# Product 0 of the last stage made at the end of the scan, six weight blocks loaded ahead, constants waited for where they are read

### What is the reference?

```python
def mixer_block(x, s_ssm, s_ssm_conv, s_gdn, s_gdn_conv, segments,
                norm_w, w_in, ssm_conv_w, ssm_conv_b, ssm_dt_bias, ssm_a_log, ssm_d, ssm_norm_w,
                gdn_conv_w, gdn_dt_bias, gdn_a_log, gdn_norm_w, w_ssm_out, w_gdn_out, w_o):
    f32 = jnp.float32
    ...
    y_ssm = y_ssm.reshape(bsz, L, D_INNER) * jax.nn.silu(z.astype(f32))
    y_ssm = rmsnorm(y_ssm.reshape(bsz, L, SSM_GROUPS, D_INNER // SSM_GROUPS),
                    ssm_norm_w.reshape(SSM_GROUPS, D_INNER // SSM_GROUPS))
    y_ssm = y_ssm.reshape(bsz, L, D_INNER).astype(x.dtype) @ w_ssm_out
    y_gdn = rmsnorm(y_gdn, gdn_norm_w) * jax.nn.silu(gate.reshape(bsz, L, GDN_HEADS, GDN_DV).astype(f32))
    y_gdn = y_gdn.reshape(bsz, L, GDN_HEADS * GDN_DV).astype(x.dtype) @ w_gdn_out
    merged = jax.nn.sigmoid(mg_ssm) * y_ssm + jax.nn.sigmoid(mg_gdn) * y_gdn
    x = x + merged @ w_o
    return x, hs.astype(x.dtype), new_ssm_conv, S.astype(x.dtype), new_gdn_conv

def conv_ffn(x, s_conv, norm_w, w_up, conv_w, conv_b, w_down):
    h = rmsnorm(x, norm_w)
    gt, up = split_cols(h @ w_up, (D_FF, D_FF))
    gt, new_conv = causal_dwconv(gt, s_conv, conv_w)
    return x + (jax.nn.silu(gt + conv_b) * up) @ w_down, new_conv
```

### What was edited?

`tail_w` grows from two to six blocks and holds units 0 to 5 by the end of the scan, in four transfers issued where one was. The output products change their order: the SSM products of channel blocks 0 and 1 come first, then their two gated delta products, then blocks 2 and 3, so that the six blocks loaded early are those of products 0 to 3. The PSUM tensor of the scan is shared with the tail. Product 0 (units 0 and 1) is made in bank 2 of it by TensorE after the last state update of the scan and before the last transposes of the scan (`turn_out`); the tail begins with product 1, and product `i` uses bank `(i + 2) % 6`. The tail has 28 rotating buffers where it had 16. Its constants are issued after unit 31 (before: after unit 5), `x` after unit 23 (before: after unit 5), the gates after unit 8 (before: after unit 3); they have two semaphores, and engines wait for them where they first read them.

```diff
--- before.py
+++ after.py
@@ -1675,7 +1675,7 @@
                         pool.tensor_tensor(mats[n % 2][0:c, l, :, :], AT[0:c, :, :], bmid(lev[0:c, l, :], HH), ALU.mult).then_inc(p_mat, 1)
 
 
-def scan_phase(nc, d, tab, con, scratch, sums, own, S0, h0, first_chunk, tail_w, outputs_written):
+def scan_phase(nc, d, tab, con, scratch, sums, own, S0, h0, first_chunk, tail_w, ps, used, outputs_written):
 
 
 
@@ -1722,13 +1722,9 @@
 
             return own[:, first:first + n, OWN_AT[r]:OWN_AT[r] + c]
 
-        ps = ctx.enter_context(nc.psum_tensor(f"{tag}_ps", [P, 8, 512], F32))
-
         def bank(n, m, w):
 
             return ps[:, n, 0:m * w].rearrange("p (m w) -> p m w", w=w)
-
-
 
         def both(which, pair, l, m=c):
 
@@ -1777,7 +1773,7 @@
         nl = levels - 1
         loaded, sums_in = Loads(nc, f"{tag}_loaded", len(cd)), Loads(nc, f"{tag}_sums_in", len(cd))
         consts_in = Loads(nc, f"{tag}_consts_in", 1, 3)
-        next_in = Loads(nc, f"{tag}_next_in", 1)
+        next_in = Loads(nc, f"{tag}_next_in", 3, 2)
         run_in = Loads(nc, f"{tag}_run_in", 1, 2)
         zeroed, eps_set, sel_copied = E("zeroed"), E("eps_set"), E("sel_copied")
 
@@ -1861,7 +1857,10 @@
             sp.dma_start(S_run[:, 0, :, :].rearrange("p h v -> p (h v)"), d["gdn_old"]).then_inc(run_in.sems[0], 16)
             load(2)
 
-            sp.dma_start(tail_w[:, :, :, :], d["w_out"][0, :, 0:2 * KD, :].rearrange("p (a k) n -> p a k n", a=2)).then_inc(next_in.sems[0], 16)
+            for m in range(2):
+                sp.dma_start(tail_w[:, 2 * m:2 * m + 2, :, :], d["w_out"][m, :, 0:2 * KD, :].rearrange("p (a k) n -> p a k n", a=2)).then_inc(next_in.sems[0], 16)
+            for m in range(2):
+                sp.dma_start(tail_w[:, 4 + m, :, :], d["w_out"][m, :, 2 * KD:3 * KD, :]).then_inc(next_in.sems[m + 1], 16)
             store_h(0, NFULL - 2)
 
             sp.wait_ge(m_inter.sem, m_inter.at(NFULL - 2))
@@ -1872,6 +1871,8 @@
             store_S(1, NFULL - 1)
             sp.wait_ge(outputs_written, OUTPUTS["running_gdn"])
             sp.wait_ge(next_in.sems[0], next_in.at(0))
+            for m in range(2):
+                sp.wait_ge(next_in.sems[m + 1], 16)
 
         @block.tensor
         def _(pe):
@@ -2144,6 +2145,12 @@
             k_in(0, 0)
             q_sizes(0)
             chunks(pe, body)
+            pe.wait_ge(v_ys.sem, v_ys.at(last_round))
+            pe.wait_ge(v_S1.sem, v_S1.at(last_round))
+            pe.wait_ge(next_in.sems[0], next_in.at(0))
+            for part in range(2):
+                full_product(pe, ps[:, EARLY_BANK, 0:NTAIL], tail_w[:, part, :, :],
+                             own[:, OZ + KD * part:OZ + KD * part + KD, DEAD:NOWN], part == 0, part == 1).then_inc(used, 1)
             pe.wait_ge(a_on.sem, a_on.at(last_round))
             pe.wait_ge(v_o2.sem, v_o2.at(last_round))
             turn_out(last_round)
@@ -2584,12 +2591,20 @@
             chunks(pool, body)
 
 
-def tail_phase(nc, d, ones, own, gates, first_w, outputs_written):
+EARLY_UNITS, EARLY_BANK = 6, 2
+
+
+def out_product(i):
+    four, one = divmod(i, 4)
+    return 2 * four + one % 2, one // 2
+
+
+def tail_phase(nc, d, ones, own, gates, first_w, ps, used, outputs_written):
 
     N, ND = NTAIL, NTAIL - HALO
     NY = ZT + OT
     UW = N + HALO
-    RAW, BANKS, FIRST = 16, 6, 2
+    RAW, BANKS, FIRST = 28, 6, EARLY_UNITS
 
     OUT, WO, UP, DOWN = 0, 2 * KD, 3 * KD, 3 * KD + 2 * FT
     NPROD = 4 * KD + 2 * FT
@@ -2598,7 +2613,7 @@
     for i in range(NPROD):
         unit_first.append(len(units))
         if i < WO:
-            m, y = divmod(i, 2)
+            m, y = out_product(i)
             units += [("w_out", m, 2 * KD if y else KD * part, KD, i, part == 0, y == 1 or part == 1) for part in range(1 if y else 2)]
         elif i < UP:
             units.append(("w_o", i - WO, 0, KD, i, True, True))
@@ -2620,23 +2635,25 @@
         w = [first_w[:, i] for i in range(FIRST)] + [sb(f"t_w{i}", [P, KD, P]) for i in range(FIRST, RAW)]
         cw, cb, old, new = sb("t_cw", [P, FT, W3]), sb("t_cb", [P, FT]), sb("t_old", [P, FT, HALO]), sb("t_new", [P, FT, 2 * HALO])
         U, Y, V = sb("t_U", [P, 2, UW]), sb("t_Y", [P, 2, N]), sb("t_V", [P, FT, ND])
-        ps = ctx.enter_context(nc.psum_tensor("t_ps", [P, BANKS, 512], F32))
-        nps = ctx.enter_context(nc.psum_tensor("t_nps", [P, 2, 512], F32))
+        nps = ps[:, BANKS:BANKS + 2, :]
 
         def sem(name):
             return nc.alloc_semaphore(f"t_{name}")
 
         w_in = [sem(f"w_in{i}") for i in range(RAW)]
-        gates_in, x_in, consts_in = sem("gates_in"), sem("x_in"), sem("consts_in")
-        used, evacuated, merged_done = sem("used"), sem("evacuated"), sem("merged_done")
+        gates_in, x_in, norms_in, taps_in = sem("gates_in"), sem("x_in"), sem("norms_in"), sem("taps_in")
+        evacuated, merged_done = sem("evacuated"), sem("merged_done")
         squared, summed, ln_done, rstd_done, scaled, eps_set = (sem(n) for n in (
             "squared", "summed", "ln_done", "rstd_done", "scaled", "eps_set"))
         staged, old_put, first_tap, taps, silu, v_done, new_got = (sem(n) for n in (
             "staged", "old_put", "first_tap", "taps", "silu", "v_done", "new_got"))
         block = ctx.enter_context(nc.Block())
 
+        def bank_of(i):
+            return (i + EARLY_BANK) % BANKS
+
         def place(i):
-            return ps[:, i % BANKS, 0:ND if i >= DOWN else N]
+            return ps[:, bank_of(i), 0:ND if i >= DOWN else N]
 
         def evacuated_before(i):
 
@@ -2657,17 +2674,20 @@
                     sp.wait_ge(used, s - RAW + 1)
                 sp.dma_start(w[s % RAW][:, 0:n, :], d[name][m, :, k:k + n, :]).then_inc(w_in[s % RAW], 16)
 
-            load(FIRST)
-            load(FIRST + 1)
+            for s in range(FIRST, FIRST + 3):
+                load(s)
             sp.dma_start(mg[:, :, :], gates).then_inc(gates_in, 16)
-            for s in range(FIRST + 2, FIRST + 4):
+            for s in range(FIRST + 3, 3 * KD):
                 load(s)
             sp.dma_start(x[:, :, :], d["x"][:, :, T - N:T]).then_inc(x_in, 16)
-            for place_, name in ((nw, "norm_ffn"), (nf, "norm_f"), (cb, "ffn_b")):
-                sp.dma_start(place_[:, :], d[name]).then_inc(consts_in, 16)
+            for s in range(3 * KD, 4 * KD):
+                load(s)
+            for place_, name in ((nw, "norm_ffn"), (nf, "norm_f")):
+                sp.dma_start(place_[:, :], d[name]).then_inc(norms_in, 16)
             for place_, name in ((cw, "ffn_w"), (old, "ffn_old")):
-                sp.dma_start(place_[:, :, :], d[name]).then_inc(consts_in, 16)
-            for s in range(FIRST + 4, NU):
+                sp.dma_start(place_[:, :, :], d[name]).then_inc(taps_in, 16)
+            sp.dma_start(cb[:, :], d["ffn_b"]).then_inc(taps_in, 16)
+            for s in range(4 * KD, NU):
                 load(s)
             sp.wait_ge(new_got, FT)
             sp.dma_start(d["ffn_new"], new[:, :, :]).then_inc(outputs_written, 16)
@@ -2684,7 +2704,7 @@
                 pe.wait_ge(squared, t + 1)
                 pe.matmul(nps[:, rnd, 0:n], ones[:, :], sq[:, t % 2, 0:n], start=(m == 0), stop=(m == KD - 1)).then_inc(summed, 1)
 
-            for i in range(NPROD):
+            for i in range(1, NPROD):
                 bank_free(pe, i)
                 if i == WO:
                     pe.wait_ge(merged_done, KD)
@@ -2739,8 +2759,8 @@
                 if p >= 2:
                     act.wait_ge(taps, (W3 - 1) * (p - 1))
                     act.wait_ge(new_got, p - 1)
-                act.activation(U[:, s, 0:NQ], ps[:, i % BANKS, 0:NQ], ACT.Copy)
-                act.activation(U[:, s, UW - TS:UW], ps[:, i % BANKS, NQ:N], ACT.Copy).then_inc(staged, 1)
+                act.activation(U[:, s, 0:NQ], ps[:, bank_of(i), 0:NQ], ACT.Copy)
+                act.activation(U[:, s, UW - TS:UW], ps[:, bank_of(i), NQ:N], ACT.Copy).then_inc(staged, 1)
                 act.wait_ge(staged, p + 1)
                 act.wait_ge(old_put, p + 1)
                 if p >= 2:
@@ -2752,8 +2772,9 @@
                 act.activation(Y[:, p % 2, :], Y[:, p % 2, :], ACT.Silu).then_inc(silu, 1)
 
             act.preload_act_table_set("natural_log_exp_and_others")
-            act.wait_ge(consts_in, 80)
             for i in range(NPROD):
+                if i == UP:
+                    act.wait_ge(taps_in, 48)
                 if i == DOWN:
                     act.preload_act_table_set("natural_log_exp_and_others")
                 if i == UP:
@@ -2812,13 +2833,14 @@
                 i, s = UP + 2 * p + 1, p % 2
                 product_ready(dve, i)
                 dve.wait_ge(silu, p + 1)
-                dve.tensor_tensor(V[:, p, 0:OWN], Y[:, s, 0:OWN], ps[:, i % BANKS, HALO:NQ], ALU.mult)
-                dve.tensor_tensor(V[:, p, OWN:ND], Y[:, s, NQ:N], ps[:, i % BANKS, NQ:N], ALU.mult).then_inc(v_done, 1)
```

(14 more changed lines are left out.)

### What did one profiled run look like?

How to read it: one execution, slowest core, us unless ns; L and a number is a source line. 1 busy time by engine, 2 the same in 40 slices (tenths; PEclk the granted TensorE clock), 3 DMA queues, 4 the chain that set the end, 5 groups by cost and what they waited for, 6 DMA issues and landing times. The chain is left out here.

```text
span 1220.5 us, 23527 instructions; the slowest of 8 cores (1202.1 to 1220.5 us)
## 1 busy us (share of the span) xinstructions
PE 1096.4 (90%) x8821; PEld 1029.9 (84%) x8821; DVE 747.4 (61%) x1588; ACT 498.7 (41%) x1156; POOL 357.4 (29%) x418
## 2 busy tenths in 40 slices
PE   3589999999999987899699999997999977989996
PEld 2579999999999987789588888885787857989996
DVE  4888888847888763731477777765887870123211
ACT  3545555535555534543344344434364530023310
POOL 1154555525555511600422221122332400001100
PEclk9799999999999997899799999997988897999998
DMA  6013333342333358979433222302031017998870
GB/s 186 10 38 111 97 114 97 115 105 77 112 111 103 107 161 248 321 234 252 122 79 79 63 51 64 70 2 63 2 80 71 18 53 252 327 329 289 280 237 19
DMA packets 98772, 157.05 MB, mean 129 GB/s; under 512 B 22765, under 2 KB 63213, under 8 KB 97893
## 3 DMA queue, kind: packets, MB, share of 16 engines
q1 hardware_dynamic: 98661, 155.55, 42.4%
HBM read 131.00 MB, written 24.53 MB: 127 GB/s over the span
## 5 line engine op out<-in xcount | busy, mean ns | idle before, releaser
L447 PE MATMUL pps<-h_hi,pwh 128*128 128x262 f32 x1008 | 289.4, 287 | 19.9 <-DVE pwl L654 10.1
L447 PE MATMUL pps<-h_lo,pwh 128*128 128x262 f32 x1008 | 288.2, 286 | 0.0
L447 PE MATMUL pps<-h_hi,pwl 128*128 128x262 f32 x1008 | 288.1, 286 | 0.0
L447 PEld LDWEIGHTS pps<-h_hi,pwh 128*128 128x128 f32 x1008 | 192.8, 191 | 21.1 <-DVE pwl L654 10.5
L447 PEld LDWEIGHTS pps<-h_lo,pwh 128*128 128x128 f32 x1008 | 193.2, 192 | 0.0
L447 PEld LDWEIGHTS pps<-h_hi,pwl 128*128 128x128 f32 x1008 | 192.7, 191 | 0.0
L689 DVE SCALAR_TENSOR_TENSOR p_flat<-p_flat,p_cw 128x1047 f32<-128x1047 f32 x108 | 146.1, 1354 | 0.1
L1675 POOL TENSOR_TENSOR f_mats<-f_AT,c_levels 128x512 f32<-128x512 f32 x49 | 60.3, 1265 | 150.3 <-DVE f_AT L1619 150.3
L654 DVE TENSOR_TENSOR pwl<-pw,pwh 128x512 fp32r<-128x512 f32 x72 | 79.2, 1100 | 23.2 <-ACT pwh L516 22.5
L1651 DVE TENSOR_TENSOR f_D<-f_D,f_ps 128x128 f32<-128x128 f32 (+1 forms) x336 | 69.5, 269 | 38.6 <-PE f_ps L1502 38.1
L158 PE MATMUL t_ps<-t_hn,t_w 128*128 128x134 f32 x608 | 70.2, 277 | 0.0
(11 more groups left out here) (391 smaller groups left out, 2320.5 us busy)
## 6 DMA issues: line engine op xcount, KB each, us to landing
t_w<-in_w_up SPq DMA_DIRECT2D x38, 512.0 KB, 5.4
projected<-pO SPq DMA_DIRECT2D x36, 522.0 KB, 4.7
pw<-in_w_in SPq DMA_DIRECT2D x72, 256.0 KB, 4.3
o_w<-in_w_own SPq DMA_DIRECT2D x35, 512.0 KB, 9.0
t_w<-in_w_out SPq DMA_DIRECT2D x20, 512.0 KB, 11.9
t_w<-in_w_down SPq DMA_DIRECT2D x14, 512.0 KB, 4.8
c_first_w<-in_w_own SPq DMA_DIRECT2D x10, 512.0 KB, 9.8
c_xb<-projected SPq DMA_DIRECT2D x17, 256.0 KB, 4.4
```

Source lines behind the costliest of these rows:

```text
L447: ins = pe.matmul(out, l[s % RING][:, k, :], r[b][:, j, k, :], start=(begins and k == 0 and a == 0), stop=(k == HK - 1 and a == 2), skip_g ...
```

### How fast was the old version?

| | |
|---|---|
| time, median of two runs | 1224.86 us |
| the profiled execution's own time | 1222.61 us |
| span of the profiled core (5), the slowest | 1220.5 us |
| spans of the eight cores | 1202.1 to 1220.5 us |
| granted TensorE clock, mean of each core | 0.950 to 0.959 |
| TensorE busy over the span | 1096.4 us (90%) |
| DMA over the span | 157.05 MB, 129 GB/s |
| the tail's first matmul | 1010.21 us |
| TensorE, its waits for loads of `w_out` in the tail | 4.9 us in 2 waits, the longest 2.9 us |
| TensorE, its wait for ScalarE at the end of the scan | 4.8 us |

### Faster or slower?

New time over old: 0.9895, so faster.

The changed kernel takes 1212.17 us (median of 12 runs) where the kernel before took 1223.66 us in the same series (11 runs). Four of the 12 runs (1230.6 us and more) and one of the 11 (1252.2 us) met a slower state of the chip; without them the medians are 1210.8 and 1223.6 us. The ratio of these is 0.9895, with a 95% interval of 0.9875 to 0.9916: 12.8 us less. The profiled execution took 1210.17 us; the span of its slowest core, now core 4, is 1208.0 us.

A forecast was written before the change was run, and what follows sets the result against it. The prediction took TensorE to bound the tail, with gaps and a low clock ahead of 1028.47 us. It summed 1224.9 - 14.2 + 2 = 1212.7 us, between 1208.5 and 1217.5.

The forecast's parts named there:

- a gain of 14.2 us: Start of the tail: the eighth unit ends at 1021.1 us, where eight units stood at 1035.3 us before.
- its two deductions: Scan end and tail: about 1 us for delay or low clock, about 1 us for waits, 2 us taken off the gain.
- About 1 us for a delayed end of the scan or a start at low clock: Scan end and tail start: about 1 us lost to a late scan end or to TensorE starting at low clock.
- The delay that the forecast put at 1 to 2 us: End of the scan: product 0, if run at half clock, delays the last transposes by 1 to 2 us.
- About 1 us for waits behind the gates: Tail: about 1 us of waits, as the gates' transfer lies ahead of unit 9 in the queue.
- unit 9: Tail load behind the gates: with 3.2 MB ahead at roughly 300 GB/s, lands about when it is wanted.
- the product's 3.7 us and the blocks' gain: Scan end and tail start: product 0 largely in 4.85 us of idle time, four units in place; together 14.2 us.
- The constants: Tail loads: constants issued behind unit 31 still arrive before the feed-forward part; no time given for them.
- The deeper ring: Rotating buffers of the tail: 28 in place of 16 change nothing after 1065 us.

### Why was the prediction right in time and mechanism, and where two of its terms were off?

**The main cause.** TensorE has a shorter way from the end of the scan to the first product with `w_o`, because the weight blocks ("units", 512 KB each) that it multiplies first in the tail, the last stage, are there before it starts, and because it makes product 0 (units 0 and 1) in time in which it was idle. From its last transposes of the SSM output to the first `w_o` matmul, called the distance here, it took 57.9 to 64.1 us (mean of eight cores 61.4) and takes 51.3 us now. No core waits for a load in it any more; before, each did, for 1.9 to 6.1 us. On core 5 before, the slowest, the product stage alone, from the first matmul of the tail to the last gated product, was 54.4 us: 24 units at 1.83 us are 43.9, waits for loads 4.9, low clock at the start 2.1 (two units in 5.76 us), low clock behind the second wait 3.2 (18 units in 36.10 us, 32.9 at full clock), which sums to 54.1. The same stage is 42.2 us on core 4 now: 22 units are 40.3, low clock at the start 1.9. So 3.7 us went with the product, 4.9 with the waits and 3.2 with the clock that fell behind them.

**The forecast was 1212.7 us, from a gain of 14.2 us less 2 us; 1212.2 us was measured.** It took that eight units stood at 25.1 us after the start of the tail and would stand at 10.9. They stand at 12.9 now (two made in the scan, four in the tail in 9.21 us, two more at 1.83), so the gain of the stage is 12.2 us. The net figure was right; its two deductions were not, and that their errors cancelled is luck. So is in part that the time came out within half a microsecond: between the runs that can be compared the gain is 12.8 us (ratio 0.9895), not 12.2, and the kernel before took 1223.7 us in this series where the forecast started from 1224.9.

- *About 1 us for a delayed end of the scan or a start at low clock.* The low clock at the start costs 1.9 us. The granted clock is 1.00 up to 1007 us and 0.65 and 0.50 (1.2 GHz) in the next two windows, although product 0 filled the idle time 3 us earlier: the engine had done only the 0.72 us of transposes in the 3 us ahead of the tail. With product 0 moved back into the tail the loss was 2.0 us, so the early product neither causes nor cures it. The end of the scan, on the other hand, was not delayed but came 0.5 us sooner: product 0 ran at full clock (3.92 us), and so did the transposes behind it (0.72 us in place of 1.22, and 1.22 again with product 0 back in the tail). The delay that the forecast put at 1 to 2 us for a product at half clock would by its own figures be 2.4 us (7.3 us of product in 4.85 us of idle time); it did not come to that.
- *About 1 us for waits behind the gates.* There was none, on any core. The forecast judged unit 9, the first load behind the merge gates, to land about when it is wanted. The estimate from the trace is 1.5 us of slack: the 3.2 MB up to and with it had arrived by 1020 us (246 GB/s from 1007 to 1020), and TensorE came to it at 1021.5. A load never ends a wait, and TensorE runs from 1006.84 us for 42.16 us without a stop. The stretch from 1022 to 1049 us shows 324 GB/s, more than the 286 GB/s that a 512 KB unit every 1.83 us uses up.

**Product 0 alone brought nothing, late constants alone at most little.** The forecast put the product's 3.7 us and the blocks' gain into one sum, which is right for both together. With product 0 moved to the scan alone, the time was the same as before (ratio 1.000, 0.997 to 1.003): TensorE came to the tail with no block at hand, and waited 9 to 12 us for loads in place of 2 to 6. With the blocks there, the same product is worth 4.3 us of the distance (55.6 us without it, 51.3 with it). With only two blocks ahead and everything else as changed, the distance was 55.2 to 60.0 us, mean 57.6: the four further blocks are worth 6.3 us given the rest. Late constants alone gave the kernel before a mean of 59.1 us where it had 61.4, and with everything else as changed, gates, `x` and constants put back to the front made it 52.8 us, 1.5 more. All but the ratio compare a later session with the first, in which alone the kernel before and the changed one were profiled; and the three amounts (4.3, 6.3 and 1.5) are each what is lost when one part is taken away, so they need not add up to the 10.1 us of all. The six blocks alone in the kernel before, the new order of the products, and the later gates and `x` by themselves were not run.

**The constants were judged by half of what they do.** The forecast asked only whether they still arrive in time behind unit 31, and they do. In front, it is not mostly their place in the queue that costs. With gates, `x` and constants issued early again, all engines waiting for the constants at their start, and the six blocks ahead, waits for loads were at most 1.4 us. The two cores that lost most (3.5 and 5.5 us, of 12 us lost by all eight together) stood 3.3 and 3.7 us for a PSUM bank, as VectorE had first waited 18 us for all constants and had gated nothing. What VectorE waits for, which the forecast did not price, is thus the larger part of what this piece brings once the blocks are there. This is read from the waits; no run moved VectorE's wait alone.

**The deeper ring was rightly left out.** The forecast gave 28 rotating buffers in place of 16 nothing. With 16 in the changed kernel no core waited for a load.

**Why the slowest core gained more than the mean.** The mean gain of the distance is 10.1 us, that of the slowest core before 12.7. Before, three of the four pairs of cores (0 and 1, 2 and 3, 4 and 5) have the longer product stage on the core that reached the tail later (54.5 against 52.0, 51.3 against 48.3, 54.4 against 48.5 us); in the fourth, 2 us apart, it is the other way round. The slowest core is a late one, so it met the waits at their worst. With two blocks ahead, a core that started 10 us before its neighbour got about 410 GB/s until the neighbour began to load, and both had about 320 from then on; the late one waited 8.7 us for loads, the early one 5.4. The Trainium skill, HBM Reference, "Specifications (TRN2)", says that two cores of a domain share its bandwidth, with about 358 GB/s each when both stream and about 425 for one alone; the 410 of the early core agrees with that, and the 320 GB/s or so of cores that stream together lie somewhat below its share. That this sharing is what makes the late core the slow one is argued from these numbers, not isolated by a run.

**What did not come from the change.** The span of the slowest core fell by 12.5 us: 3.4 because its tail starts sooner (only 0.5 of it at the end of the scan; the rest is the spread among cores and executions further up), 12.2 from the stage, less 1.1 for `w_up` (93.4 us against 92.4; before, the cores had 92.2 to 93.8), 0.1 between the two, and 1.9 between the last vector operation and the end of the span. Those last terms vary by as much between the cores of one run. That 3.4 us won ahead of the stage and 3.1 us lost behind it nearly cancel is luck, too, as the forecast took the stage's gain for the whole.

### What carries over to other kernels?

Work moved into an idle gap only pays if what follows is ready: if the next stage starts by waiting for its loads, first have the blocks for its first 10 us or so resident, as the product cost nothing and brought nothing without them. A wait for a load can cost TensorE as much again in low clock. Of the waits in the tail of the kernel before, those of up to 2.2 us and one of 2.91 us cost at most half a microsecond of clock, but four others, of 2.9 to 4.0 us, cost 1.7 to 3.2 us. So when a wait for a load is priced, the clock behind it belongs to the price. Let each engine wait for a small constant where it reads it; a wait put first for convenience kept a PSUM bank occupied and, on two of eight cores, stopped another engine.

### What did the runs show of the hardware?

In the sessions of the experiments TensorE was granted a clock between 1.2 and 2.4 GHz for a whole stage. In the changed kernel with product 0 back in the tail, core 3 shows 0.81 over 50 us of the `w_up` stage while core 4 shows 1.00: 366 matmul records against 439. In the other session, windows of 20 us show 0.82 to 0.93 on the cores looked at. The Trainium skill, TensorE: Matmul & The Clock Gate, "Seeing it yourself", tells of a peak-current limit that takes a whole die to 13/16 of the clock (0.8125). The 0.81 agrees with the figure, but in that run the cores of one die did not all have it: cores 4 and 5 needed 92.5 us for the `w_up` stage, cores 6 and 7 107.

In the changed kernel with only two blocks loaded ahead, core 0's transfers fell from 399 to 315 GB/s between windows 4 us apart, a few us after its neighbour began to load (the time scales of the two may differ by a few us), with nothing in its own program that changes there: it streams 512 KB blocks before and after. Two other pairs show the same. How fast a stage can load thus seems to depend on when the neighbour gets there.
